# Key products of a chunked RWKV-7 stage: 64x128 TensorE tiles become 64x64 ones, and a bias subtraction moves into a constant

### Which function is being tuned?

```python
def step(state, inp):
    r_t, w_t, k_t, v_t, kk_t, a_t = inp
    sa = jnp.einsum('bhvk,bhk->bhv', state, -kk_t)
    state = (state * w_t[:, :, None, :]
             + sa[..., :, None] * (kk_t * a_t)[..., None, :]
             + v_t[..., :, None] * k_t[..., None, :])
    return state, jnp.einsum('bhvk,bhk->bhv', state, r_t)
...
bias = table[t5_bucket(sel - q_pos[None, :, None])]
logits = jnp.einsum('bqhd,bqkhd->bqkh', qb, k_sel) * scale + bias
probs = jax.nn.softmax(logits, axis=2)
```

### What does the change do?

`multiply_first` and `multiply_second` made each product of keys with 64 rows and 128 columns of weights. Now each one is two matmuls with 64x64 weights, one for each half of the output partitions. Both functions are also called earlier in the slot: ahead of `level_sums_turned` instead of behind it. In the first stage GpSimd's subtractions of the first column of each head's bias vector, and a memset, are gone; the one-hot constant has its first column subtracted on the host instead, so that the product has the difference at once, and the store of the bias vectors waits for their copies alone.

```diff
+    onehot = onehot - onehot[:, 0:1]
...
-                    sp.wait_ge(bias_less, HEADS + 1)
+                    sp.wait_ge(bias_copied, HEADS)
...
-            for h in range(HEADS):
-
-                pool.wait_ge(bias_copied, h + 1)
-                pool.tensor_tensor(vec[:, h, 1:BVEC], vec[:, h, 1:BVEC], vec[:, h, 0:1].broadcast_to([P, BVEC - 1]), ALU.subtract).then_inc(bias_less, 1)
-            pool.wait_ge(bias_less, HEADS)
-            pool.memset(vec[:, :, 0:1], 0.0).then_inc(bias_less, 1)
...
-            def multiply_square(h, f):
+            def multiply_first(h, f):
                 if not 0 <= f < TILES:
                     return
                 pe.wait_ge(by_time[h], 3 * (f + 1))
...
-            def multiply_first(h, f):
-                if not 0 <= f < TILES:
-                    return
                 for q in range(2):
                     F, R = fac(f)[:, 2 * h + q, :, :], own[:, 2 * h + q, R_O, :]
-                    for e, k in enumerate(half):
-                        if f == OWN_TILE:
-                            pe.matmul(bank[h][:, e, (q * 4 + 1) * N:(q * 4 + 2) * N], F[k, KB0, :], R[k, half[0]], start=True, stop=True)
-                        last = pe.matmul(bank[h][:, e, (q * 4 + 2) * N:(q * 4 + 3) * N], F[k, KB0, :], F[k, A_F, half[0]], start=True, stop=True)
+                    for x in half:
+                        for e, k in enumerate(half):
+                            if f == OWN_TILE:
+                                pe.matmul(bank[h][x, e, (q * 4 + 1) * N:(q * 4 + 2) * N], F[k, KB0, x], R[k, half[0]], start=True, stop=True)
+                            last = pe.matmul(bank[h][x, e, (q * 4 + 2) * N:(q * 4 + 3) * N], F[k, KB0, x], F[k, A_F, half[0]], start=True, stop=True)
                 last.then_inc(products1[h], 1)
...
-                    for e, k in enumerate(half):
-                        last = pe.matmul(bank[h][:, e, q * 4 * N:(q * 4 + 1) * N], F[k, KB1, :], F[k, A_F, half[1]], start=True, stop=True)
-                        if f == OWN_TILE:
-                            last = pe.matmul(bank[h][:, e, (q * 4 + 1) * N:(q * 4 + 2) * N], F[k, KB1, :], R[k, half[1]], start=True, stop=True)
+                    for x in half:
+                        for e, k in enumerate(half):
+                            last = pe.matmul(bank[h][x, e, q * 4 * N:(q * 4 + 1) * N], F[k, KB1, x], F[k, A_F, half[1]], start=True, stop=True)
+                            if f == OWN_TILE:
+                                last = pe.matmul(bank[h][x, e, (q * 4 + 1) * N:(q * 4 + 2) * N], F[k, KB1, x], R[k, half[1]], start=True, stop=True)
                 last.then_inc(products2[h], 1)
...
                     elif k == 7:
-                        multiply_square(h, s + 1)
+                        multiply_first(h, s + 1)
+                    elif k == 8:
+                        multiply_second(h, s + 1)
                     elif k == 9:
                         own_chunk(h, s + 1)
                 for h, s, k in levels:
...
                     if k in (3, 5):
                         into_state(h, s - 1, k // 5)
-                    elif k == 7:
-                        multiply_first(h, s + 1)
-                    elif k == 8:
-                        multiply_second(h, s + 1)
```

More of the change, by code:

```diff
@@ L246, in project @@
         r_mixed, v_shifted, v_mixed, gate_copied, factors, stored = [S(n) for n in ("r_mixed", "v_shifted", "v_mixed", "gate_copied", "factors_done", "factors_stored")]
-        biased, bias_copied, bias_less, skewed = [S(n) for n in ("bias_product", "bias_copied", "bias_less_farthest", "bias_skewed")]
+        biased, bias_copied, skewed = [S(n) for n in ("bias_product", "bias_copied", "bias_skewed")]
         STORED = 16 * FACTORS
```

### Where does the old version spend its time?

One profiled execution on the slowest core, in us unless ns is written; L12 is line 12 of the kernel. 1 busy time (PEld: TensorE's weight loads), 2 busy tenths in 40 slices (PEclk: granted clock), 3 DMA queues, 4 the chain that ended last, 5 costly groups with the idle time before them and its releaser, 6 DMA issues. The chain is left out here.

```text
span 800.1 us, 18332 instructions; the slowest of 8 cores (788.1 to 800.1 us)
## 1 busy us (share of the span) xinstructions
PE 691.5 (86%) x8080; PEld 516.4 (65%) x8080; DVE 469.7 (59%) x736; ACT 303.5 (38%) x482; POOL 123.0 (15%) x105
## 2 busy tenths in 40 slices
PE   3699899997951779999999999999999875999965
PEld 0248777674720359769867887778977543888854
DVE  2734549897698376777742332333234147999973
ACT  2333244342461112232224233333223126777762
POOL 0828123153093000000100000000000000000000
PEclk9659999998985879999999999999979957999988
DMA  8303910505202920003050402020094408999910
GB/s 248 96 0 109 156 69 36 162 29 165 80 26 79 297 69 8 29 4 106 5 132 2 108 3 55 2 55 2 5 306 143 156 4 279 329 344 346 344 72 26
DMA packets 40574, 89.79 MB, mean 112 GB/s; under 512 B 3952, under 2 KB 23824, under 8 KB 35248
## 3 DMA queue, kind: packets, MB, share of 16 engines
q1 hardware_dynamic: 40496, 88.63, 36.2%
HBM read 78.13 MB, written 10.49 MB: 111 GB/s over the span
## 5 line engine op out<-in xcount | busy, mean ns | idle before, releaser
L1429 DVE COPY_PREDICATED inverse_and_transpose<-shape_table_but_identity,ps_level 128x512 f32<-128x512 uint32 (+1 forms) x80 | 53.9, 673 | 143.1 <-PE ps_level L993 118.0
L1291 ACT ACTIVATE level_product<-ps_level 128x256 f32<-128x256 f32 x80 | 30.8, 385 | 179.8 <-PE ps_level L972 179.0
L1126 PE MATMUL acc_after_side_steps<-x_then_h,w_attention 128*128 128x512 f32 x128 | 65.9, 644 | 19.9 <-DMA w_attention<-w_attn 19.9
L129 PE MATMUL acc<-h_hi,w_hi 128*128 128x512 f32 x160 | 66.5, 416 | 8.2 <-POOL h_lo L459 4.3
L982 PEld LDWEIGHTS ps_level<-inverse_and_transpose,level_product 64*64 64x64 f32 x1280 | 44.8, 137 | 32.3 <-issue 27.6
L1131 PE MATMUL acc_after_side_steps<-w_attention,x_then_h 128*128 128x128 f32 x512 | 65.2, 281 | 0.0
L131 PE MATMUL acc<-h_lo,w_hi 128*128 128x512 f32 x160 | 64.3, 402 | 0.0
L130 PE MATMUL acc<-h_hi,w_lo 128*128 128x512 f32 x160 | 64.2, 401 | 0.0
L1131 PEld LDWEIGHTS acc_after_side_steps<-w_attention,x_then_h 128*128 128x128 f32 x512 | 59.6, 191 | 1.9
L1356 POOL TENSOR_TENSOR state<-state_before_decay,chunk_decays 128x128 f32<-128x128 f32 x32 | 13.8, 432 | 296.4 <-DVE state_before_decay L1448 296.4
L982 PE MATMUL ps_level<-inverse_and_transpose,level_product 64*64 64x64 f32 x1280 | 56.1, 228 | 1.3 <-issue 0.8
(11 more groups left out here) (282 smaller groups left out, 1485.5 us busy)
## 6 DMA issues: line engine op xcount, KB each, us to landing
x_then_h<-w_units SPq DMA_DIRECT2D x24, 1024.0 KB, 10.7
w_raw<-w_in SPq DMA_DIRECT2D x19, 512.0 KB, 4.6
w_attention<-w_units SPq DMA_DIRECT2D x9, 1024.0 KB, 13.0
rwkv_factors<-bias_then_factors SPq DMA_DIRECT2D x16, 512.0 KB, 6.1
factors<-rwkv_factors SPq DMA_DIRECT2D x32, 256.0 KB, 4.8
keys<-w_units SPq DMA_DIRECT2D x8, 1024.0 KB, 11.4
w_attention<-w_attn SPq DMA_DIRECT2D x12, 512.0 KB, 7.6
x_then_h<-xT SPq DMA_DIRECT2D x16, 256.0 KB, 9.2
```

The lines of the kernel that those rows point to most:

```text
L129: pe.matmul(out, a_hi, b_hi, start=first, stop=False)
L1126: last = pe.matmul(ps_side[:, 0, :], rows, kept.h[:, b, cut[x]], start=(b == 0), stop=(b == KB - 1))
L1429: dve.copy_predicated(tt[h][s % 2][:, x, :, :], region(l + 1, x), ps_l[h][:, x, :, :]).then_inc(level_added[h], 1)
```

### How long did it take before?

| what | value |
|---|---|
| median of 3 runs | 802.52 us |
| the profiled execution | 801.43 us; span 800.1 us on its slowest core (core 1) |
| spans of the 8 cores | 788.1 to 800.1 us, mean granted TensorE clock 0.910 to 0.927 |
| busy in the span | PE 691.5 us, DVE 469.7 us, ACT 303.5 us, POOL 123.0 us |
| 290 to 400 us | PE busy 109.5 of 110 us, DVE 79.0 us |
| 400 to 500 us | PE busy 98.1 of 100 us, DVE 34.6 us |
| 500 to 590 us | PE busy 87.3 of 90 us, DVE 29.2 us |

### Did it help?

Run time went down by 0.79%.

The kernel after the change takes 797.48 us (median of 20 runs) beside 803.12 us for the kernel before (20 runs). The ratio is 0.9921, with a 95% interval of 0.9901 to 0.994: 6.3 us less, with 4.8 to 8.0 us in the interval. The ratio leaves out the runs in which one half of the chip showed a lower clock; that is why it says 6.3 us and the two medians 5.6 us. It is faster and inside the range, but by less than the 9 us of the forecast. The profiled execution took 799.91 us, and its slowest core (core 4) has a span of 798.6 us.

The account below looks back on a forecast made before the run. TensorE was taken to bound the key-product stretch, 290 to 590 us. Groups (9 to 11 us) plus place (1.6) less VectorE (2) were taken as 10: 802.5 - 10 + 1 for the third stage = 793.5 us, range 788 to 800.5.

Parts of the forecast that it names:

- TensorE sets the time there: Key-product stretch, 290 to 590 us: TensorE is busy for all but a few microseconds, so savings come off almost directly.
- A group falls by up to 0.35 us; count 0.25 to 0.30: Key-product groups: each falls from 0.59 towards 0.24 us; 36 counted, 12.6 us at most, 9 to 11 us expected.
- The allowance for a poorer overlap: Key-product groups: the array's quarters may overlap less well, so 0.25 to 0.30 us is counted per group, not 0.35.
- The earlier place adds 0.1 us in 16 slots: Second group ahead of the level-sum transposes: it fills TensorE's wait there, some 0.1 us in 16 slots, 1.6 us.
- VectorE will take 2 us back from 290 to 400 us: VectorE is busy 79 of 110 us there, so some shortened slots will wait for it; 2 us taken off the gain.
- The first groups bring nothing: Groups that run before 290 us, in a stretch that waits for weights: no gain.
- The bias part counts zero: Bias subtraction: removes 6.6 us of GpSimd, but GpSimd later idles 9.43 us and TensorE does not wait for it; zero.
- 1 us for what the third stage gives back: Third stage: it may give back 1 us of the gain.

Follow-up runs that it names:

- all six kernels traced without a hold of the transfers: Before, after (0.9921), tiles alone on before (0.9961), place alone on before (1.0023), after plus 96 unread products (1.0038), before plus 32 (0.9997).
- Shifting the code alone: Unread small products added at the start of TensorE's second-stage work: 96 in the kernel after, 1.0038 of before; 32 in the kernel before, 0.9997.

### Why was the prediction right, and where its sum missed?

**The main cause.** The kernel is 6.3 us faster (ratio 0.9921, 0.9901 to 0.994) because a group of key products fell from 0.59 to 0.25 us of TensorE's time in a stretch where TensorE hardly rests (busy 294.9 of the 300 us from 290 to 590 us before). ScalarE copies a level product 80 times in the second stage, and each copy's start begins a slot. From the first to the 66th copy the median core took 264.6 us and not 275.5 us: 10.9 us less. With the 64x64 tiles alone it took 267.2 us, so the tiles carry 8.3 us, and the whole kernel was 0.9961 of before (0.993 to 0.9993). Part of the gain was then lost in the last 14 slots, the late stretch, which took 56.2 us and not 53.9 us.

**"TensorE sets the time there": right.** Up to the 66th copy the slots without key products kept their length to 0.01 us, and the others gave up all that was saved.

**"A group falls by up to 0.35 us; count 0.25 to 0.30": the mechanism was right, the term too small.** Sixteen 64x64 matmuls over the four quarters take 0.24 to 0.25 us, as the row of another 64x64 group had shown. The slots fell by 0.36 us each. The allowance for a poorer overlap was not needed. (The terms of the sum, 10 + 1.6 - 2, make 9.6 us, which it took as 10.)

**"The earlier place adds 0.1 us in 16 slots": the mechanism was right, the split wrong.** It is 0.23 us in the one slot per tile where nothing else filled the wait for the level sums, and 0.03 us in another: 1.8 us over seven tiles, where 1.6 us was the forecast. It holds only with the new tiles: with the wide products moved and nothing else, the stretch up to the 66th copy took 1.9 us more than before, since the narrow group ahead of a wide one then held TensorE for 0.35 and not 0.24 us.

**"VectorE will take 2 us back from 290 to 400 us": wrong.** Nearly all shortened slots there kept their full gain; the 30th slot gave back 0.14 us, and on the three cores that lost most there TensorE stood 0.1 to 0.6 us at the start of a block of 256 instructions, and not for VectorE. A wait for VectorE that the kernel before doesn't have comes later, where the side work has ended: 0.54 us in the 68th slot of the kernel after, with the transfers held and without.

**"The first groups bring nothing": wrong by about 1 us.** Those of the second half of the heads come after the wait for weights, and the first measured slot fell by 0.95 us.

**"The bias part counts zero": right as far as the runs can tell.** The last product of the first stage ended at 243.3 us, and at 243.8 us before (medians of the cores); with the old subtraction and the new tiles it was 243.0 us. The first level copy started 1.2 us earlier than before, but two kernels that are the same up to there (before, with and without a later hold of transfers) differ by 1.8 us in it.

**"1 us for what the third stage gives back": right in itself, but the sum left a term out.** From the last level copy to the end it was 0.7 us. But the last slots of the second stage gave back more, and the sum had no term for them. There, in all six kernels traced without a hold of the transfers, TensorE stops for 0.8 to 4.6 us at the start of a new block of 256 instructions: at 112 of the 210 block starts whose load began in a burst of transfers (over 200 GB/s; on the core that lost most, 334 to 434 GB/s of weights for the third stage), and at 1 of 222 outside the bursts. All 72 spells of the lower clock (1.2 and not 2.4 GHz) that begin in these slots, in the same six kernels, begin during such a stop or within 2.3 us of its end; but not every stop brings one (75 of the 113 did). With the transfers of the third stage's weights held back, all these stops and all of the lower clock were gone, and the stretch took 47.4 us before the change and 46.7 us after it, the same on all eight cores. So the change is worth 0.7 us there, and in the profiled executions without the hold it cost 2.3 us: 3.0 us were lost to stops and clock. The kernel before pays this price too (53.9 and not 47.4 us). After the change, five of eight cores have a stop of 1.4 to 2.3 us in the 78th slot, where one core had one of 0.8 us before; the change adds 576 instructions to TensorE's stream and moves the rest in time against the bursts. The Trainium skill, "Runtime: NRT & Kernel Launch", Instruction fetch mechanics, states that instructions come in 16 KiB blocks of 256 through a queue of the sequencer's own, and that the cost of crossing a block's edge is mostly hidden. The packets of 16,384 bytes and the distance of 256 agree, and so do the 221 of 222 block starts outside the bursts that cost no stop over 0.7 us; inside the bursts only 98 of 210 stayed below it.

**What stays open.** On the median core of the profiled executions the change is worth 9.0 us (796.6 to 787.6 us), as much as was forecast; that is luck, as more was saved up to the 66th copy and at the first groups, and the late stretch took some of it back. The time is that of the slowest core, and there it is worth 6.3 us. Over the runs, the slowest core lies 7.1 us above the median one in the mean after the change (19 runs) and 4.7 us before it (24 runs). With the transfers held it is 7.1 us after (3 runs) and 5.6 us before (9 runs), though the late stretch is then the same on all cores, so this spread does not come from the late stops alone. The traces show where the cores part: at the first level copy already (290.0 to 298.6 us after, 290.1 to 297.1 us before), in the late stretch, and behind the last copy (171.1 to 175.1 us after). The slowest core of the profiled kernel after is behind the median by 4.6, 4.9 and 1.9 us in the three. Why the cores part outside the late stretch was not tried. Shifting the code alone, by a remainder of 127 instructions, moved the stops, and changed the late stretch by -0.3 us after the change and by +1.0 us before it. Moving the wide products alone left the number of instructions, and with it the late block starts, as before, and the late stretch took 3.5 us more, so moved times against the bursts may cost this much by themselves. So it is shown that the stops need the transfers, and that they follow the block starts, but not why the change made them cost 3.0 us more: the moved block starts and the moved times are both candidates, and how much the late stretch varies from one execution of a kernel to the next was not measured. Nor is it shown that the change is worth more once the transfers are held: 9.3 us by the ratios, against 6.3 us, but with an interval, from three runs, that holds both.

### What carries over to other kernels?

If two 64-row products in a row use 128 columns of weights and the work around them is 64x64, cut them into the four quarters: here eight wide matmuls took 0.59 us and the sixteen narrow ones in their place 0.25 us, and the narrow ones can then stand inside a run of narrow work without a change of form. A gain measured in a dense stretch isn't yet a gain at the end: look at the stretches behind it, core by core, for "issue" waits and a falling clock, and at what transfers run there. Large prefetches that start in work of many small instructions can hold up the instruction stream itself: here 6.5 us of the late stretch before the change, and 9.5 us after it.

### What did the runs show of the hardware that I had not expected?

- TensorE's stops for instructions: in the six kernels without the hold, 113 stops over 0.7 us in the late stretch lay at numbers that leave 187 when divided by 256 (or at the matmul right behind a weight load with such a number), up to 4.6 us long. The other stops over 0.7 us there were mostly the one wait of 0.8 us for ScalarE that each core has. In the two held kernels no stop there lay at such a number; in the 20th and 30th slots, where other transfers run, the held kernel after the change has some, of up to 1.6 us.
- A wide (64x128) group after a narrow (64x64) one costs the narrow one 0.11 us: 0.35 and not 0.24 us to the next start.
- One fp32 product of the code is two matmuls and two weight loads in the trace: 96 added ones made 192 matmuls more (8560 beside 8368), and cost 10.7 us. With 32 added ones the first level copy came no later (293.2 us, and 294.6 us before). A row's count of 16 in the groups above is thus eight products, two for each quarter of the array, and the 8 of a wide group, which the prediction calls eight products, are four.
